# Rope scores of the sample sequences: one fp32 product a half becomes two fp32r products on stacked key parts

## The chip, the cores and the metric

The kernel runs on one core of a Trainium2 chip. The metric is the device time of one execution in microseconds (us). TensorE is shown as two rows, PE for the products and PEld for the loading of weights, which overlaps them. VectorE is DVE, ScalarE is ACT, GpSimd is POOL, SyncE is SP.

## What is computed

One step of a two-layer decoder for 256 prompt tokens and 8 sample sequences of 8 new tokens each. Layer 0 is a chunked gating mixer with a dense feed-forward part, layer 1 is latent attention (MLA) with a top-2-of-8 expert part. The change lies in the attention of the sample sequences. Each has 1024 past keys in 8 pages of 128 rows, found through a page table, and 8 new ones:

```python
past_c = cache_latent[page_table].reshape(n_seq, past_len, KV_RANK)      # 256 wide
past_kr = cache_krope[page_table].reshape(n_seq, past_len, D_ROPE)       # 64 wide
r = rsqrt(mean((c @ w_uk) ** 2) + EPS)                                   # per key and head
s = (einsum('bqhr,bkr->bhqk', q_abs, c) * r
     + einsum('bqhd,bkd->bhqk', q_rope, kr))
prob = softmax(where(kpos <= qpos, s * ATTN_SCALE, -inf))
o_lat = einsum('bhqk,bkr->bqhr', prob, c)
```

With 8 heads and 8 queries a sequence has 64 score rows. The second product, of `q_rope` with the rotary keys `kr`, is the rope score.

## The kernel before, in words

Each engine has a program of its own, written out by hand, and engines wait for one another on counters (semaphores). An engine carries out its instructions in the order written, so an instruction that waits holds up all behind it. The order is: layer 0, then the attention weights and queries, then the prompt's attention, then the eight sample sequences one after the other, then the output projection, the router and the experts.

Most products are made of fp32 values split in two fp32r parts: a high part (a copy into an fp32r tile) and a low part (the value less its high part). `products` at L1552 makes three products of them: high by high (L1556), high by low (L1557), low by high (L1558). The page transposes, the products with the probabilities, the rope scores and a few others are plain fp32 products.

The sample sequences are run by `over_sequences` (L399), which calls a body for b = 0, a loop of three rounds with two bodies each for b = 1 to 6, and a body for b = 7. Per page p of a sequence:

- TensorE (`seq_pe`, L1845) transposes the page's latent rows and rope rows into bank 4 or 5 (`page_tr`, L1820: L1825, L1826), one page ahead of the products.
- ScalarE (`evacuate_page`, L761) copies both out of the bank: the latent's high part (L764), and the rope keys as plain fp32 into `krT`, rows 0 to 63 (L765).
- VectorE (`page_low`, L1241) makes the latent's low part (L1244) and raises `pg_lo`. TensorE waits for it before the page's key products.
- TensorE makes the key products of the page, 12 of 512 columns (L1556 to L1558), ScalarE squares them (`key_squares`, L782), VectorE sums the squares (`key_sums`, L1255).

Page 7 has no transposition ahead of its products. After page 7, VectorE makes the reciprocal root of the sums (`rstd`, ten chained steps, L938 to L943) and spreads it (L1287). Meanwhile TensorE makes the latent scores (12 products of L1556 to L1558 with 64 rows), the scores of the new keys (L1883, L1886) and in between the rope scores (L1885), two products of 64 rows by 64 and 512 columns; ScalarE copies these three out (L799). Then TensorE transposes page 0 of the next sequence, waits for L1287, transposes the scales (L1894; ScalarE copies them at L804) and goes on with page 1's transposition and page 0's products of the next sequence. VectorE goes on with L1291, L1293, `page_low` of the next sequence's page 0, the scaled scores (L1302), `page_low` of page 1, the sum (L1306), `page_low` of page 2, the maximum (L1309), `key_sums` of page 0; ScalarE makes the exponential (L810), VectorE the scaling by the sum (L1315). The next body begins on VectorE with `pick_query` (L1234: L1236 to L1239), which picks the sequence's query columns and splits the latent ones, then `key_sums` of page 1, `page_low` of page 3 and so on. TensorE transposes the probabilities after page 2 (L1832) and multiplies them with the pages after page 3 (L1841). In sequence 0 VectorE also makes four low parts of the output weights (`wo_low`, L1260) between the pages.

`link` (L926) makes VectorE wait for the instruction that it just issued. GpSimd fetches the pages of a sequence two sequences ahead of need, as soon as their buffers are free. SyncE fetches weights; for the first expert units it waits for `sa_mm`, the latent scores of the last sequence (`sp.wait_ge(sa_mm, 2 * DEC_BATCH)`).

Of the kernel before, what the change touches and what calls it, by code (L numbers as in the profile page):

```python
# [4 lines left out]
P = 128  # L5
D_MODEL, SEQ, DEC_BATCH, DEC_SEQ = 1024, 256, 8, 8
PAST_LEN, PAGE = 1024, 128
D_GATE, N_GROUPS, N_HEADS = 2048, 8, 8
# [34 lines left out]
def yoco_step(nc, xp, xs_in, c_lat, c_kr, ptab, consts, cols, b_v, sgu_g, w_in, wsT, b_s, w_out,  # L43
              kv_lat_g, kr_g, qr_g, w_ckr, w_uk, w_ukT, w_uv, w_dq, w_uq, w_o, w_router,
              d_gu, d_down, m_un, f1_row, y_p, y_s, lat_p, kr_p, lat_s, kr_s, v_s):
    f32, f32r, i32 = mybir.dt.float32, mybir.dt.float32r, mybir.dt.int32
    ALU, ACT, AX = mybir.AluOpType, mybir.ActivationFunctionType, mybir.AxisListType.X
    MUL, ADD, SUB = ALU.mult, ALU.add, ALU.subtract
    ctx = ExitStack()
    with ctx:  # L50
# [22 lines left out]
        def area(kb, *shape, r=False):  # L73


            n = 1
            for s in shape:
                n *= s
            assert int(kb * 256) + n <= ARENA and kb * 32 == int(kb * 32)
            name = f"at{kb}_{n}" + ("_r" if r else "")  # L80
            if name not in placed:
                placed[name] = nc.alloc_sbuf_tensor_at(name.replace(".", "_"), [P, n], f32r if r else f32,
                                                       offset=slab_at + int(kb * 1024))
            v = placed[name][:, :]
            if len(shape) == 2:
                return v.rearrange("p (a b) -> p a b", a=shape[0])
            if len(shape) == 3:
                return v.rearrange("p (a b c) -> p a b c", a=shape[0], b=shape[1])
            if len(shape) == 4:
                return v.rearrange("p (a b c d) -> p a b c d", a=shape[0], b=shape[1], c=shape[2])  # L90
            return v
# [39 lines left out]
        qrS = area(32, DEC_BATCH, N_HEADS, DEC_SEQ)  # L131
# [21 lines left out]
        cTp = (area(34, 2, PAST_LEN, r=True), area(W_KB + 32, 2, PAST_LEN, r=True))  # L153
        wukp = (area(W_KB + 40, 2, N_HEADS * D_NOPE, r=True), area(0, 2, N_HEADS * D_NOPE, r=True))
        qabp = (area(24, 2, N_HEADS * DEC_SEQ, r=True), area(24.5, 2, N_HEADS * DEC_SEQ, r=True))
        krT = area(42.25, PAST_LEN)
        S = area(46.34375, NKEYS)
        stmp = area(52, NKEYS)
        Rs = area(56.25, NKEYS)
# [2 lines left out]
        qrb = area(26, N_HEADS * DEC_SEQ)  # L162
# [272 lines left out]
        mm = nc.tensor.matmul  # L435
# [111 lines left out]
        def _(act):  # L547
            A = nc.scalar.activation
# [212 lines left out]
            def evacuate_page(b, p):  # L761
                act.wait_ge(pg_tr, 8 * b + p + 1)
                k = bank[4 + p % 2]
                A(cTp[0][:, :, p * P:(p + 1) * P], k[:, 0:2 * P].rearrange("p (r q) -> p r q", r=2), ACT.Copy)  # L764
                A(krT[0:64, p * P:(p + 1) * P], k[0:64, 2 * P:3 * P], ACT.Copy).then_inc(pg_ev, 1)  # L765

            def evacuate_probs(b):
                act.wait_ge(st_tr, b + 1)
# [152 lines left out]
        def _(dve):  # L921
# [312 lines left out]
            def pick_query(b):  # L1234
                q = qaS[:, bass.ds(b, 1), :, :].rearrange("p a r q -> p (a r) q")
                CP(qab, q)  # L1236
                link(CP(qabp[0], q))
                TT(qabp[1], q, qabp[0].bitcast(f32), SUB)
                CP(qrb[0:64], qrS[0:64, bass.ds(b, 1), :, :].rearrange("p a h q -> p (a h q)")).then_inc(q_picked, 1)  # L1239

            def page_low(b, p):  # L1241
                c = slice(p * P, (p + 1) * P)
                dve.wait_ge(pg_ev, 8 * b + p + 1)
                TT(cTp[1][:, :, c], bank[4 + p % 2][:, 0:2 * P].rearrange("p (r q) -> p r q", r=2),  # L1244
                   cTp[0][:, :, c].bitcast(f32), SUB).then_inc(pg_lo, 1)

# [13 lines left out]
                TT(wo_parts(n)[1][:, k:k + 2, :], weights(IT_WO + n)[:, k:k + 2, :],  # L1260
                   wo_parts(n)[0][:, k:k + 2, :].bitcast(f32), SUB).then_inc(aw_lo, 1)

            SEQ_LINKS = 16
            seq_base = count[0]

            def seq_dve(b, par, kth, first):
# [266 lines left out]
        def _(pe):  # L1533
# [311 lines left out]
            def seq_pe(b, par, kth, first):  # L1845
                if first:
                    pe.wait_ge(pg_first[par], 64 * kth + 64)
                    page_tr(b, par, 0)
                    page_tr(b, par, 1)
                for p in range(N_PAGES):  # L1850
                    if p == 1:
                        pe.wait_ge(pg_ready[par], 192 * kth + 192)
                    if 0 < p < N_PAGES - 1:
                        page_tr(b, par, p + 1)
                    pe.wait_ge(pg_lo, 8 * b + p + 1)
                    if not (first and p < 2):
                        pe.wait_ge(kk_sq, 8 * b + p - 1)
                    if not first and p == 0:
                        pe.wait_ge(sb_ev, 3 * b)
                    if not first and p == 1:  # L1860
                        pe.wait_ge(rr_ev, 2 * b)
                    if first and p < 2:
                        pe.wait_ge(o_lo, 6 + 2 * p)
                    for hf in range(2):
                        for r in range(2):
                            i = products(bank[2 * (p % 2) + hf][:, :], [x[:, r, p * P:(p + 1) * P] for x in cTp],
                                         [x[:, r, hf * 512:(hf + 1) * 512] for x in wukp], r == 0, r == 1)
                    i.then_inc(kk_mm, 1)
                    if p == 2 and not first:
                        probs_tr(b - 1)  # L1870
                    if p == 3 and not first:
                        outputs_mm(b - 1, 1 - par)
                pe.wait_ge(q_picked, b + 1)
                if not first:
                    pe.wait_ge(so_done, b)
                for n in range(2):
                    for r in range(2):
                        i = products(bank[6 + n][0:64, :], [x[:, r, :] for x in qabp],
                                     [x[:, r, n * 512:(n + 1) * 512] for x in cTp], r == 0, r == 1)
                    i.then_inc(sa_mm, 1)  # L1880
                pe.wait_ge(kk_sq, 8 * b + 7)
                for r in range(2):
                    mm(bank[5][0:64, 384:448], qab[:, r, :], cTn[:, r, SEQ:NTOK], start=(r == 0), stop=(r == 1))  # L1883
                for n in range(2):
                    mm(bank[n][0:64, :], qrb[0:64, :], krT[0:64, n * 512:(n + 1) * 512], start=True, stop=True).then_inc(sb_mm, 1)  # L1885
                mm(bank[5][0:64, 448:512], qrb[0:64, :], krTn[0:64, SEQ:NTOK], start=True, stop=True).then_inc(sb_mm, 1)  # L1886
                if not is_last(b):
                    pe.wait_ge(pg_first[1 - par], 64 * (kth + par) + 64)
                    page_tr(b + 1, 1 - par, 0)
                pe.wait_ge(s_const, 32)  # L1890
                pe.wait_ge(kk_rstd, b + 1)
                for n in range(2):
                    for p in range(4 * n, 4 * n + 4):
                        i = T(rr_bank(p), sksb[:, p, :], ident)  # L1894
                    i.then_inc(rr_tr, 1)
                if not is_last(b):
                    pe.wait_ge(sb_ev, 3 * b + 3)
                    pe.wait_ge(ss_a, 3 * b + 1)
                    page_tr(b + 1, 1 - par, 1)
# [229 lines left out]
```

## Time and profile before

| | us |
|---|---|
| median of 3 runs | 1796.74 |
| lowest and highest | 1795.12 and 1800.05 |
| the profiled execution | 1800.11 |
| its span, first to last instruction | 1798.3 |

| engine | busy us | share of the span |
|---|---|---|
| PE | 1696.1 | 94% |
| PEld | 1419.0 | 79% |
| DVE | 1244.5 | 69% |
| ACT | 960.9 | 53% |
| POOL | 83.6 | 5% |

Times in the views are counted from the start of the span. The mean granted clock of TensorE is 0.981 of full speed. A matmul's row lasts until its modelled end and overlaps the next one, so what a product costs in a row of them is the distance from start to start. An idle time in brackets names what ended it.

### The profile page before, as it was taken

The page shows a single profiled execution, that of the slowest core. Times are in us where ns is not written, and L with a number is a line of the kernel's source. Part 1 is how long each engine was busy: PE and PEld are TensorE (multiplying, and loading weights), DVE is VectorE, ACT ScalarE, POOL GpSimd, SP SyncE. Part 2 cuts the span into 40 slices and gives each one's busy share as a digit, 9 for nine tenths or more (in the row PEclk, how much of TensorE's full clock was granted, in tenths as well). Part 3 has the DMA queues.
Part 4 walks back from the last instruction along what each step waited for, and adds up shares of the span by engine and source line. Part 5 has one row for each costly group of instructions (what it writes and reads, how often), then busy time and mean ns, then how long its engine had stood idle before and what let it go on. Part 6 is the DMA issues. An engine that isn't in the chain of part 4 may idle for free.

```text
span 1798.3 us, 24541 instructions
## 1 busy us (share of the span) xinstructions
PE 1696.1 (94%) x8758; PEld 1419.0 (79%) x8758; DVE 1244.5 (69%) x1621; ACT 960.9 (53%) x1195; POOL 83.6 (5%) x152
## 2 busy tenths in 40 slices
PE   7999999999988899999997899999999999999994
PEld 6698989989875667777775788888888888888883
DVE  5467365553368675555636888889898888898884
ACT  5343243332344464444433577677777777777772
POOL 0000000000001101221101000000000000000001
PEclk9999999999989999999998999999999999999997
DMA  8442433344313001111015599899999989899993
GB/s 316 132 129 79 155 117 141 141 141 147 111 60 120 22 9 30 44 44 29 29 48 223 211 352 379 346 372 373 341 381 339 386 345 379 343 379 350 381 368 107
DMA packets 73932, 377.81 MB, mean 210 GB/s; under 512 B 8528, under 2 KB 19040, under 8 KB 36800
## 3 DMA queue, kind: packets, MB, share of 16 engines
q1 hardware_dynamic: 64256, 351.82, 51.8%
q0 software_dynamic: 6720, 16.15, 3.0%
q10 hardware_dynamic: 2880, 8.83, 1.2%
q8 instruction: 48, 0.79, 0.2%
q14 instruction: 28, 0.23, 0.0%
HBM read 368.23 MB, written 8.54 MB: 210 GB/s over the span
## 4 chain that ended last, share of the span: by engine, by line
issue 47%; PE 39%; DVE 9%; ACT 2%; DMA 1%; POOL 0%; DVEq 0%; SPq 0%; POOLq 0%; ACTq 0%; PEldq 0%
PE bank L1556 11%; PE bank L1558 11%; PE bank L1557 11%; PE bank L1841 2%; DVE sks L1255 1%; ACT at L782 1%; PE bank L1761 1%; PE bank L1651 1%; DVE rs_t L941 0%; DVE rs_t L942 0%; DVE st L1309 0%; PE bank L1894 0%; PE bank L1786 0%; DMA at<-in_w_in 0%; DMA at<-expert_rows,row_i 0%
## 5 line engine op out<-in xcount | busy, mean ns | idle before, releaser
L1556 PE MATMUL bank<-at_r,at_r 128*128 128x512 f32 (+3 forms) x2076 | 760.9, 367 | 21.2 <-PE bank L1558 9.2
L1558 PE MATMUL bank<-at_r,at_r 128*128 128x512 f32 (+3 forms) x2076 | 748.5, 361 | 0.0
L1557 PE MATMUL bank<-at_r,at_r 128*128 128x512 f32 (+3 forms) x2076 | 747.9, 360 | 0.0
L1334 DVE TENSOR_TENSOR at_r<-at,at_r 128x2048 fp32r<-128x2048 f32 x264 | 597.1, 2290 | 80.1 <-ACT at_r L822 75.0
L822 ACT ACTIVATE at_r<-at 128x2048 fp32r<-128x2048 f32 x264 | 496.3, 1913 | 1.5 <-PE bank L1558 1.3
L1556 PEld LDWEIGHTS bank<-at_r,at_r 128*128 128x128 f32 (+1 forms) x2076 | 388.5, 187 | 83.1 <-issue 16.9
L1558 PEld LDWEIGHTS bank<-at_r,at_r 128*128 128x128 f32 (+1 forms) x2076 | 388.3, 187 | 54.9
L1557 PEld LDWEIGHTS bank<-at_r,at_r 128*128 128x128 f32 (+1 forms) x2076 | 389.3, 188 | 50.6
L952 DVE TENSOR_TENSOR at_r<-at,at_r 128x2048 fp32r<-128x2048 f32 x56 | 128.1, 2290 | 104.7 <-ACT at_r L579 104.6
L579 ACT ACTIVATE at_r<-at 128x2048 fp32r<-128x2048 f32 x57 | 109.1, 1914 | 136.8 <-PE bank L1558 89.2
L1255 DVE TENSOR_REDUCE sks<-at 128x8 f32<-128x1024 f32 x64 | 77.8, 1216 | 79.1 <-ACT at L782 79.1
L782 ACT ACTIVATE at<-bank 128x512 f32<-128x512 f32 x128 | 69.4, 594 | 94.7 <-PE bank L1558 84.1
L1556 PE MATMUL bank<-at_r 128*128 128x512 f32 x256 | 105.5, 412 | 7.9 <-DVE at_r L1244 7.8
L863 ACT ACTIVATE at_r<-bank 128x256 fp32r<-128x256 f32 x88 | 34.0, 387 | 147.2 <-PE bank L1992 147.2
L1558 PE MATMUL bank<-at_r 128*128 128x512 f32 x256 | 100.4, 392 | 0.0
L1557 PE MATMUL bank<-at_r 128*128 128x512 f32 x256 | 99.9, 390 | 0.0
L875 ACT ACTIVATE at<-bank 128x256 f32<-128x256 f32 x88 | 33.9, 385 | 65.6 <-PE bank L1558 65.6
L1556 PEld LDWEIGHTS bank<-at_r 128*128 128x128 f32 x256 | 48.1, 188 | 20.7 <-DVE at_r L1244 11.1
L1558 PEld LDWEIGHTS bank<-at_r 128*128 128x128 f32 x256 | 48.0, 188 | 10.9
L1557 PEld LDWEIGHTS bank<-at_r 128*128 128x128 f32 x256 | 48.3, 189 | 8.2
L1431 DVE TENSOR_TENSOR at_r<-bank,at_r 128x256 fp32r<-128x256 f32 x88 | 36.9, 419 | 18.6 <-ACT at_r L863 18.6
L1098 DVE TENSOR_TENSOR at<-bank,at 128x320 f32<-128x320 f32 x22 | 10.8, 490 | 55.1 <-PE bank L1558 55.1
(315 smaller groups left out, 1342.9 us busy)
## 6 DMA issues: line engine op xcount, KB each, us to landing
at<-in_m_un SPq DMA_DIRECT2D x264, 1024.0 KB, 4.8
at<-in_d_gu SPq DMA_DIRECT2D x22, 1024.0 KB, 4.9
at<-in_w_in SPq DMA_DIRECT2D x16, 1024.0 KB, 6.3
at<-in_d_down SPq DMA_DIRECT2D x11, 1024.0 KB, 4.9
at<-in_w_out SPq DMA_DIRECT2D x8, 1024.0 KB, 5.0
at<-in_c_lat POOLq DMA_DIRECT2D x64, 128.0 KB, 2.3
at<-in_w_o SPq DMA_DIRECT2D x2, 2048.0 KB, 10.3
expert_rows<-at ACTq DMA_DIRECT2D x8, 512.0 KB, 8.8
```

The lines of the kernel that those rows point to most:

```text
L579: A(dense_high_part[h], raw[i], ACT.Copy).then_inc(u_hi, 1)
L782: i = A(sjunk[:, 4 * hf:4 * hf + 4, :], bank[2 * (p % 2) + hf].rearrange("p (h d) -> p h d", h=4), ACT.Square)
L822: A(high_part[hi_slot[q]], raw[raw_slot[q]], ACT.Copy).then_inc(u_hi, 1)
L863: A(hmT[0][:, j % 2, :, :], bank[4 + j % 2][:, 0:2 * P].rearrange("p (k s) -> p k s", k=2), ACT.Copy).then_inc(e_trd, 1)
L952: TT(low_part[i], raw[i], dense_high_part[h].bitcast(f32), SUB).then_inc(u_lo, 1)
L1255: RED(sks[:, p, :], sjunk, AX, ADD).then_inc(kk_red, 1)
L1334: TT(low_part[raw_slot[q]], raw[raw_slot[q]], high_part[hi_slot[q]].bitcast(f32), SUB).then_inc(u_lo, 1)
L1431: TT(hmT[1][:, j % 2, :, :], bank[4 + j % 2][:, 0:2 * P].rearrange("p (k s) -> p k s", k=2), hmT[0][:, j % 2, :, :].bitcast(f32), SUB).the ...
L1556: mm(out, xh, wh, start=first, stop=False)
L1557: mm(out, xh, wl, start=False, stop=False)
L1558: return mm(out, xl, wh, start=False, stop=last)
L1841: mm(o, Cpg[par][:, p, r * P:(r + 1) * P], PT[:, p, :], start=(p == 0), stop=False)
```

## The change

`krT`, the transposed rope keys in fp32, becomes `krp`, an fp32r tile of the same size and place. ScalarE's copy writes its rows 0 to 63 with the high part. VectorE's `page_low` first writes the low part into rows 64 to 127 of the same columns. `pick_query` still copies the rope query as fp32 (`qrb`, for the new keys), and now also makes its high part twice, in rows 64 to 127 and in rows 0 to 63 of `qrp[0]`, with a `link`, and its low part in `qrp[1]`. So one fp32r product over 128 rows gives high query by high key plus high query by low key, and a second one over 64 rows adds low query by high key. The number of links in a sequence goes from 16 to 17.

```diff
-        krT = area(42.25, PAST_LEN)
+        krp = area(42.25, PAST_LEN, r=True)
+        qrp = [area(k, N_HEADS * DEC_SEQ, r=True) for k in (25.5, 25.75)]
...
-                A(krT[0:64, p * P:(p + 1) * P], k[0:64, 2 * P:3 * P], ACT.Copy).then_inc(pg_ev, 1)
+                A(krp[0:64, p * P:(p + 1) * P], k[0:64, 2 * P:3 * P], ACT.Copy).then_inc(pg_ev, 1)
...
-                CP(qrb[0:64], qrS[0:64, bass.ds(b, 1), :, :].rearrange("p a h q -> p (a h q)")).then_inc(q_picked, 1)
+                qr = qrS[0:64, bass.ds(b, 1), :, :].rearrange("p a h q -> p (a h q)")
+                CP(qrb[0:64], qr)
+                CP(qrp[0][64:P], qr)
+                link(CP(qrp[0][0:64], qr))
+                TT(qrp[1][0:64], qr, qrp[0][0:64].bitcast(f32), SUB).then_inc(q_picked, 1)

             def page_low(b, p):
                 c = slice(p * P, (p + 1) * P)
                 dve.wait_ge(pg_ev, 8 * b + p + 1)
+                TT(krp[64:P, c], bank[4 + p % 2][0:64, 2 * P:3 * P], krp[0:64, c].bitcast(f32), SUB)
                 TT(cTp[1][:, :, c], bank[4 + p % 2][:, 0:2 * P].rearrange("p (r q) -> p r q", r=2),
                    cTp[0][:, :, c].bitcast(f32), SUB).then_inc(pg_lo, 1)
...
-            SEQ_LINKS = 16
+            SEQ_LINKS = 17
...
                 for n in range(2):
-                    mm(bank[n][0:64, :], qrb[0:64, :], krT[0:64, n * 512:(n + 1) * 512], start=True, stop=True).then_inc(sb_mm, 1)
+                    c = slice(n * 512, (n + 1) * 512)
+                    mm(bank[n][0:64, :], qrp[0], krp[:, c], start=True, stop=False)
+                    mm(bank[n][0:64, :], qrp[1][0:64], krp[0:64, c], start=False, stop=True).then_inc(sb_mm, 1)
```

## Rows read from the trace of the kernel before

**Rows 1.** Busy time by stretch: us, busy by engine, granted clock, DMA share, GB/s.
```profile
626.00:924.00 298.00, 287.76 (x1504) 221.97 (x1505) 175.49 (x332) 134.55 (x325) 55.89 (x104) 1.00 0.11 31
1000.00:1798.00 798.00, 767.00 (x3472) 629.27 (x3470) 672.81 (x519) 557.07 (x479) 5.69 (x6) 0.98 0.90 346
```
**Rows 2.** Timeline of SyncE's DMA queue: start, us, queue, line, what.
```profile
920.72 178.98 SPq L468 DMA_DIRECT2D at<-in_m_un  x42
```
**Rows 3.** Waits of PE, 640 to 960: us in total, times, longest.
```profile
PE bank L1556 <- DVE at_r L1244: 6.9, 11, 1.3
PE bank L1894 <- DVE at L1287: 2.6, 8, 0.7
```
**Rows 4.** Timeline of PE at the end of sequence 3: start, us, line, what.
```profile
770.80 1.93 PE L1885 MATMUL bank<-at,at 64*64 64x512 f32 x4
772.57 0.27 PE L1886 MATMUL bank<-at,at 64*64 64x64 f32 x2
773.60 1.04 PE L1894 MATMUL bank<-K,at 128*64 128x128 f32 x8 [0.28 <-DVE at L1287]
```
**Rows 5.** The chain of work, same place, in order of time: start, us, what.
```profile
768.89 1.23 DVE sks L1255
773.03 0.44 DVE at L1287
```
**Rows 6.** Timeline of DVE and PEld at the same turn.
```profile
770.60 0.23 DVE L941 TENSOR_TENSOR rs_t<-sks 128x64 f32<-128x64 f32 x1
770.86 0.22 DVE L942 SCALAR_TENSOR_TENSOR rs_t<-rs_t,rs_m 128x64 f32<-128x64 f32 x1
773.50 0.22 DVE L1291 TENSOR_TENSOR at<-bank,at 64x64 f32<-64x64 f32 x1
774.22 0.42 DVE L1244 TENSOR_TENSOR at_r<-bank,at_r 128x256 fp32r<-128x256 f32 x1
774.77 0.19 PEld L1556 LDWEIGHTS bank<-at_r 128*128 128x128 f32 x1
```
**Rows 7.** Timeline of DVE and PE from page 2 to page 3 of sequence 4.
```profile
779.38 0.42 DVE L1244 TENSOR_TENSOR at_r<-bank,at_r 128x256 fp32r<-128x256 f32 x1 [1.64 <-ACT at L765]
783.81 0.29 DVE L1238 TENSOR_TENSOR at_r<-at,at_r 128x128 fp32r<-128x128 f32 x1
784.02 0.18 DVE L1239 COPY at<-at 64x64 f32 x1
784.12 1.20 DVE L1255 TENSOR_REDUCE sks<-at 128x8 f32<-128x1024 f32 x1
785.25 0.41 DVE L1244 TENSOR_TENSOR at_r<-bank,at_r 128x256 fp32r<-128x256 f32 x1
785.71 0.50 PE L1556 MATMUL bank<-at_r 128*128 128x512 f32 x1 [0.55 <-DVE at_r L1244]
786.05 0.39 PE L1557 MATMUL bank<-at_r 128*128 128x512 f32 x1
```
**Rows 8.** Timeline at the products of page 7 of sequence 3.
```profile
764.20 0.41 DVE L1244 TENSOR_TENSOR at_r<-bank,at_r 128x256 fp32r<-128x256 f32 x1
764.66 0.19 PEld L1556 LDWEIGHTS bank<-at_r 128*128 128x128 f32 x1
764.82 0.39 PE L1556 MATMUL bank<-at_r 128*128 128x512 f32 x1
765.05 0.39 PE L1557 MATMUL bank<-at_r 128*128 128x512 f32 x1
```
**Rows 9.** Timeline at another turn, from sequence 2 to 3.
```profile
736.38 0.42 DVE L1244 TENSOR_TENSOR at_r<-bank,at_r 128x256 fp32r<-128x256 f32 x1
737.25 0.19 PEld L1556 LDWEIGHTS bank<-at_r 128*128 128x128 f32 x1 [0.39 <-issue]
```
**Rows 10.** Timeline of sequence 0: page 4's low part, and the stall at page 7.
```profile
639.13 0.42 DVE L1244 TENSOR_TENSOR at_r<-bank,at_r 128x256 fp32r<-128x256 f32 x1 [1.00 <-ACT at L765]
651.93 0.50 PE L1556 MATMUL bank<-at_r 128*128 128x512 f32 x1 [1.33 <-DVE at_r L1244]
```

## The prediction
> **What bounds the kernel now.** I read the busy time by stretch first. In the eight sample sequences (626 to 924 us) TensorE is busy for 288 of 298 us at full granted clock, and in the expert stage (from 1000 us) for 767 of 798 us; VectorE has 176 and 673 us [rows 1]. So time that TensorE gains or loses in the sequences moves the end, unless a transfer had a start of its own. It has none: the first expert weights are fetched at 920.72 us, when the last sequence's latent scores are done (the gate is in the code), so the expert stage moves as a block [rows 2]. The waits of TensorE from 640 to 960 us are then the places to look at: two kinds, both on VectorE. It waits for the low part of a page (L1244) 11 times, 6.9 us in all, and for the spread key scales (L1287) 8 times, 2.6 us [rows 3]. The first kind is four times in sequence 0 and once in each of the other seven, the second is once in every sequence. I call them B (page 3 of a sequence, for the seven) and A (the turn from the scores to the next sequence).
>
> **TensorE's gain, and where it goes.** The two rope products of a sequence are now four records, one pass each, from 770.80 to the next product at 772.57: 1.77 us [rows 4]. Afterwards they are four fp32r products of 512 columns; those start 0.23 us apart (764.82 to 765.05) [rows 8]: 0.92. The gain is 0.85 us a sequence, 6.8 in eight. It lies just ahead of A. There TensorE already stands idle for 0.28 us until L1287 [rows 4], and the chain of waits shows what L1287 hangs on: the key sums of page 7 (from 768.89), the ten small steps of the reciprocal root, the copy at 773.03 [rows 5]. That chain starts at the products of page 7 and touches nothing that the change makes faster. TensorE comes 0.85 us earlier and waits 0.85 us longer: I cost the gain at **nothing**, all eight times. If the new products were no faster than the old ones, the sum below would be the same for that reason. That ScalarE's score copies end earlier with them can bring VectorE's next step forward by hundredths of a microsecond (L1291 already starts at 773.50, with L1287 ended at 773.47 [rows 5, 6]); I leave it out.
>
> **What VectorE gets.** Eight times a sequence, page_low has one more subtraction ahead of the one that is waited for: 64x128 out of PSUM. Its length lies between the 64x64 one (0.22, L1291) and the 128x128 one (0.29, L1238) [rows 6, 7], and as a row's columns set it, I take 0.29. pick_query has two more copies of 64x64 (0.18 each, as L1239) and one more subtraction (0.22). What these take up on the engine depends on the spacing. Independent neighbours in this trace overlap: the page's subtraction starts at 785.25, though the key sums from 784.12 run 1.20 us, to 785.32, and L1239 starts 0.08 before L1238 ends [rows 7]. Chained ones start 0.03 after the end (770.60 with 0.23, then 770.86) [rows 6]. The new subtraction and one of the copies write partitions 64 to 127. All neighbouring VectorE writes around here start at partition 0, so no row shows whether the overlap outlives a change of the first partition. Ends: with overlap a subtraction adds 0.21; without, 0.29 + 0.03 = 0.32, and 0.10 more where an instruction ran just ahead of it (its 0.07 of overlap lost, 0.03 gained as gap): 0.42. Below nothing is excluded, since all this is added work. I take the dear end: the overlapping rows all lack the one thing that is new here, and an engine that must wait for its former instruction is spaced as the chained rows are.
>
> The Trainium skill (VectorE: DVE Perf Modes, section "Two Vector instructions with no wait between them") has a rule for this: an instruction whose output starts in another 32-partition quadrant than the last one into the same memory is held until every earlier Vector instruction has finished. By it the new write and the one behind it are both held, which is the dear end; without it the cheap end holds. No run here shows it yet.
>
> **Where that lands, by the dear end (cheap end in brackets).**
> B. After a sequence's turn, page_low(2) starts when ScalarE hands over the page (779.38, after 1.64 idle) and the score maximum, the exponential, the scaling and pick_query follow it in line, then the key sums and page_low(3), which releases TensorE at 785.71 [rows 7]. page_low(2): 0.32 [0.21]. pick_query: three spacings of 0.21, of which the old copy's first was 0.10 (784.02 to 784.12), and the last subtraction with 0.14: 0.21 x 3 + 0.14 - 0.10 = 0.67 [0.45]. page_low(3) right behind the key sums: 0.42 [0.21]. TensorE already waits there for 0.55, so nothing covers it: 1.41 [0.87] in each of seven sequences.
> C. Page 7 has no transpose ahead of its products, which gives a margin that the others have not: L1244 ends at 764.61, the weight load follows at 764.66, the products at 764.82 [rows 8]. With 0.42 more the load comes at 765.08. From a load that waited it takes 0.34 to the second product (785.71 to 786.05 [rows 7]): 765.42 against 765.05, 0.37 [0.16], seven times. The other pages have a transposition of the next page ahead of their products, and more margin with it.
> A. page_low(0) of the next sequence ends at 774.64, TensorE's load comes at 774.77 [rows 6]. With 0.32 and 0.05 to the load it is 775.01: 0.24. Four of the seven turns are like that, 0.96 in all [0.13 each, 0.52]. At the other three TensorE comes late enough, as at 737.25, with 0.39 of issue time, where L1244 ended at 736.80 [rows 9].
> Sequence 0. It starts with page_low(0): 0.32. Later VectorE sets the pace, with four stalls of TensorE from page 4 (L1244 at 639.13, behind an idle wait) to page 7 (1.33 us, to 651.93) [rows 10]. Followed page by page: page 4 starts from ScalarE's copy, itself 0.32 late, and ends 0.64 late. Page 5 comes behind a weight split that started from the key sums of page 2, again 0.32 late: 0.32 + 0.42 = 0.74. Page 6 comes behind these in one run: 0.74 + 0.42 = 1.16. Page 7 starts anew from the key sums of page 4, which hang on page 5: 0.74 + 0.42 = 1.16 [0.63].
> **Sum**: 1.16 + 7 x (1.41 + 0.37) + 0.96 = 14.6 us [0.63 + 7 x 1.03 + 0.52 = 8.4]. pick_query of sequence 0 costs nothing: VectorE is idle behind it until the key squares of page 0. ScalarE's copy into the new tile has the same shape as before. The profiled execution took 1800.11 us (span 1798.3), which would become 1814.7. The median shown, 1796.74, lies 3.4 us under it, so I forecast 1796.74 + 14.6 = **1811.3 us**.
>
> **The rivals.**
> Overlap goes on: the cheap end, 8.4 us, 1805.1. For it: every free pair of rows overlaps. Against: none of them changes partitions. 0.27.
> The writes across partitions are dearer than any row: 0.1 more on each of some six instructions on the path (one in page_low(2), three in pick_query, one each at pages 3 and 7), seven times, 4.2 us: 1815.5. 0.10. That the change doesn't do what it says (the fp32r products being no faster) gives no time of its own, as said above.
> The gain comes through (the other side): at A the release that the profile names would have to be wrong and the reciprocal root be done before TensorE arrives; it decides from 0.6 us of chain less (0.85 minus 0.28). If the VectorE work were also hidden, it is 1796.74 - 6.8 = 1789.9; if not, the dear end less 6.8, 1804.5, which the range holds. Against: all eight waits at A name L1287 [rows 3], and TensorE starts 0.13 behind its end. 0.03.
> Both hidden, nothing moves (1796.7): the waits at B would have to end on ScalarE; against it, the trace names VectorE for them [rows 3, 7]. 0.05.
>
> **How the numbers follow.** The forecast has 0.55. About 0.3%, 5.4 us, is what a measurement of this kernel can tell from no change. Slower by more than that: the forecast 0.55, the dearer case 0.10, and 0.22 of the 0.27 for the cheap end, which lies only 3.0 us above the line: 0.87. Within: the other 0.05 of the cheap end and the 0.05 where nothing moves: 0.10. Faster: 0.03. The range runs from the cheap end less 2 us of spread between runs (1803) to the dearer case (1816); left out are about 0.10 below it and 0.05 above.
>
> **What would show it.** Right: four products in about 0.92 us where L1885 was; the wait at A for L1287 grown from 0.28 to about 1.1; the wait at B from 0.55 to near 2.0 [0.55 + 0.87 = 1.4 by the cheap end]; a new wait of the products of page 7 on page_low; the new subtraction starting after the end of the instruction ahead, not before. Wrong: if page_low's pair starts 0.21 apart, the cheap end holds; if the wait at A stays at 0.3 us, the gain came through; if B stays at 0.55, VectorE was not what released it.

## The result and the profile after

| | us |
|---|---|
| before, beside it | 1795.93 (1793.3 to 1800.05) |
| after, median of 4 runs | 1824.12 (1821.71 to 1828.92) |
| ratio | 1.0155 [1.0140, 1.0171] |
| profiled execution after, its span | 1823.93, 1822.2 |

The change costs 28 us, where the prediction had 14.6. The sign and the place are as forecast; half of the size is not. I read the trace after in the order of the prediction.

First the waits of TensorE from 640 to 960 us, which answer [rows 3] (what waited, for whom: us in total, times, longest):

```profile
PE bank L1562 <- DVE at_r L1250: 16.6, 10, 1.9
PE bank L1902 <- DVE at L1293: 4.4, 8, 0.9
```

L1562 is the first key product (L1556 before), L1250 the latent low part (L1244 before), L1902 the transposed scales and L1293 their spreading (L1894 and L1287 before). The wait for the low part grew from 6.9 to 16.6 us, as B was to; the wait at A only from 2.6 to 4.4. These two rows give 11.5 us more waiting, or 12.2 with the 0.72 us at page 4 of sequence 0, a wait that now ends ahead of the window (at 636.32). That is not 28.

VectorE ahead of page 3 of sequence 3 (start, us, line, what; in brackets the idle time before it):

```profile
744.82 0.42 DVE L1250 TENSOR_TENSOR at_r<-bank,at_r 128x256 fp32r<-128x256 f32 x1
745.16 1.27 DVE L1315 TENSOR_REDUCE st<-at 64x1 f32<-64x1088 f32 x1
...
749.93 0.19 DVE L1242 CAST at_r<-at 64x64 fp32r x1
750.13 0.19 DVE L1243 CAST at_r<-at 64x64 fp32r x1
750.35 0.22 DVE L1244 TENSOR_TENSOR at_r<-at,at_r 64x64 fp32r<-64x64 f32 x1
750.50 1.20 DVE L1261 TENSOR_REDUCE sks<-at 128x8 f32<-128x1024 f32 x1
751.73 0.28 DVE L1249 TENSOR_TENSOR at_r<-bank,at_r 64x128 fp32r<-64x128 f32 x1
752.03 0.42 DVE L1250 TENSOR_TENSOR at_r<-bank,at_r 128x256 fp32r<-128x256 f32 x1
```

L1249 is the new subtraction. The key sums end at 751.70 and L1249 starts at 751.73, 0.03 behind; L1250 starts 0.30 after it, 0.02 behind its end. The overlap is lost on both sides of the write into partitions 64 to 127, while L1315, with no change of partitions, still starts 0.08 ahead of the end of L1250. That is the dear end, row by row (0.29 + 0.03 = 0.32 forecast, 0.30 here). By the Trainium skill (VectorE: DVE Perf Modes, section "Two Vector instructions with no wait between them") both are held instructions; the trace agrees.

TensorE at the same place, the answer to the stall in [rows 7]:

```profile
750.29 0.27 PE L1832 MATMUL bank<-K,at 128*64 128x128 f32 x1
752.50 0.80 PE L1562 MATMUL bank<-at_r 128*128 128x512 f32 x1 [1.94 <-DVE at_r L1250]
753.10 0.63 PE L1563 MATMUL bank<-at_r 128*128 128x512 f32 x1
753.52 0.63 PE L1564 MATMUL bank<-at_r 128*128 128x512 f32 x1
...
756.02 0.40 PE L1564 MATMUL bank<-at_r 128*128 128x512 f32 x1
```

The wait is 1.94, forecast 1.96. What the prediction did not have is behind it: the products start 0.43 us apart instead of 0.23, up to 756.02. Eight steps take 3.52 us here; at the pace of [rows 7] and [rows 8] (0.34, then seven times 0.23) they take 1.95. The difference is 1.6 us.

The busy time by stretch says why. Columns are us, busy by engine (PE, PEld, DVE, ACT, POOL), granted clock, DMA share, GB/s:

```profile
622.00:944.00 322.00, 298.28 (x1503) 228.58 (x1504) 201.61 (x421) 135.17 (x325) 55.77 (x104) 0.97 0.10 29
672.00:674.00 2.00, 2.00 (x11) 1.63 (x10) 1.85 (x3) 0.90 (x4) 0.00 (x0) 1.00 0.00 0
710.00:712.00 2.00, 1.02 (x4) 0.83 (x5) 1.50 (x4) 1.74 (x5) 0.00 (x0) 0.89 0.00 0
712.00:714.00 2.00, 2.00 (x6) 1.61 (x5) 1.31 (x3) 0.36 (x2) 0.00 (x0) 0.50 0.00 0
752.00:756.00 4.00, 3.50 (x8) 2.82 (x9) 2.36 (x5) 1.89 (x6) 0.00 (x0) 0.57 0.00 0
943.00:951.00 8.00, 6.63 (x20) 5.04 (x21) 4.92 (x9) 2.63 (x6) 0.00 (x0) 0.57 0.56 231
```

The granted clock is 0.97 over the sequences, where [rows 1] have 1.00. It falls to 0.50, the lower of the two levels (1.2 GHz in place of 2.4), right behind the wait at B in sequences 2 to 7, for some 3.5 us each time, and once more at the last turn (943 to 951). Behind the same wait in sequence 1 (1.93 us, before 671.52) it stays at 1.00: 672 to 674.

**The sum of the two traces.** The spreading step (L1287 before, L1293 after) comes once in a sequence; from one to the next is a period. Before, it runs from 660.15 to 923.13 in seven periods of 37.34 to 37.84 us; after, from 657.36 to 943.12. There the first period, without a fall of the clock, is 1.83 longer; the other six are 3.32 to 3.70 longer, 3.49 in the mean. So VectorE's waits cost 1.83 a sequence and a half-clock stretch another 1.66, near the 1.6 read from the products. Page 0 of sequence 0 waits 0.29 longer and the rest of that sequence is 0.84 longer. VectorE: 0.29 + 0.84 + 7 x 1.83 = 13.9 us. Clock: 6 x 1.66 = 10.0, and 2.6 at the last turn (from the transposed scales to the tenth product behind them 3.93 us before, 6.57 after). Together 26.5. The two spans differ by 23.9: the profiled execution of before came to its sequences 3.9 us later, ahead of all that was changed, and 1.3 us are left over behind the last turn.

The rope products, which answer [rows 4]:

```profile
735.55 0.45 PE L1892 MATMUL bank<-at_r,at_r 128*64 128x512 f32 x1
735.93 0.45 PE L1893 MATMUL bank<-at_r,at_r 64*64 64x512 f32 x1
736.31 0.44 PE L1892 MATMUL bank<-at_r,at_r 128*64 128x512 f32 x1
736.68 0.44 PE L1893 MATMUL bank<-at_r,at_r 64*64 64x512 f32 x1
737.05 0.33 PE L1894 MATMUL bank<-at,at 64*64 64x64 f32 x2
...
738.36 1.03 PE L1902 MATMUL bank<-K,at 128*64 128x128 f32 x8 [0.51 <-DVE at L1293]
```

They take 1.50 us (735.55 to 737.05) instead of 1.77, at full granted clock: they start 0.38 apart and not 0.23. The gain is 0.27 a sequence where I had 0.85. The wait at A takes it up, as forecast, only smaller: 0.51 here.

### The profile page after: what moved, and what is told of

The parts are those of the page before. It is cut to its first block, busy times and chain, and to the rows that moved or that the text cites. A ratio compares the mean times of both kernels' runs of the same rounds, so it can differ in the third digit from the quotient of the medians.

```text
span 1822.2 us, 24635 instructions
## 1 busy us (share of the span) xinstructions
PE 1707.4 (94%) x8758; PEld 1425.4 (78%) x8758; DVE 1270.5 (70%) x1709; ACT 961.0 (53%) x1195; POOL 83.4 (5%) x152
## 4 chain that ended last, share of the span: by engine, by line
issue 47%; PE 38%; DVE 10%; ACT 3%; DMA 1%; POOL 0%; DVEq 0%; SPq 0%; POOLq 0%; ACTq 0%; PEldq 0%
PE bank L1562 11%; PE bank L1564 10%; PE bank L1563 10%; PE bank L1847 2%; ACT at L783 1%; DVE sks L1261 1%; PE bank L1767 1%; DVE at_r L1250 1%; PE bank L1657 1%; PE bank L1902 1%; DVE rs_t L942 0%; DVE rs_t L943 0%; DMA at<-expert_rows,row_i 0%; DVE st L1315 0%; DMA at<-in_w_in 0%
## 5 line engine op out<-in xcount | busy, mean ns | idle before, releaser
L1562 PE MATMUL bank<-at_r,at_r 128*128 128x512 f32 (+3 forms) x2076 | 761.6, 367 | 21.5 <-PE bank L1564 9.3
L1562 PEld LDWEIGHTS bank<-at_r,at_r 128*128 128x128 f32 (+1 forms) x2076 | 388.3, 187 | 84.0 <-issue 17.0
L1562 PE MATMUL bank<-at_r 128*128 128x512 f32 x256 | 111.1, 434 | 19.2 <-DVE at_r L1250 18.5
L1564 PE MATMUL bank<-at_r 128*128 128x512 f32 x256 | 103.5, 404 | 0.0
L1563 PE MATMUL bank<-at_r 128*128 128x512 f32 x256 | 103.5, 404 | 0.0
L1562 PEld LDWEIGHTS bank<-at_r 128*128 128x128 f32 x256 | 50.5, 197 | 36.0 <-DVE at_r L1250 25.4
L1564 PEld LDWEIGHTS bank<-at_r 128*128 128x128 f32 x256 | 50.2, 196 | 11.6
L1563 PEld LDWEIGHTS bank<-at_r 128*128 128x128 f32 x256 | 50.9, 199 | 8.8
```

The costliest lines, as they stand in the source:

```text
L1562: mm(out, xh, wh, start=first, stop=False)
L1563: mm(out, xh, wl, start=False, stop=False)
L1564: return mm(out, xl, wh, start=False, stop=last)
```

## The experiments

Ratios are to the kernel before on the same chip, with 95% intervals. My theory after reading the trace: the added VectorE work costs the forecast 14 us by longer waits, and the longer wait at B brings the granted clock down, which costs the rest. Rivals: the new products themselves lower the clock or cost time; the lost overlap alone is the cause; the half clock is chance and has no part.

### e5_vector_only and e6_products_only: one half of the change each

e5 keeps the new VectorE work and makes the old fp32 products (on the high key part alone). e6 makes four fp32r products of the high parts and leaves out all of the new VectorE work, so the low parts are missing.

```diff
 e5_vector_only, against after
-                    mm(bank[n][0:64, :], qrp[0], krp[:, c], start=True, stop=False)
-                    mm(bank[n][0:64, :], qrp[1][0:64], krp[0:64, c], start=False, stop=True).then_inc(sb_mm, 1)
+                    mm(bank[n][0:64, :], qrb[0:64, :], krp[0:64, c].bitcast(f32), start=True, stop=True).then_inc(sb_mm, 1)
 e6_products_only, against after
-                TT(krp[64:P, c], bank[4 + p % 2][0:64, 2 * P:3 * P], krp[0:64, c].bitcast(f32), SUB)
...
-                    mm(bank[n][0:64, :], qrp[0], krp[:, c], start=True, stop=False)
-                    mm(bank[n][0:64, :], qrp[1][0:64], krp[0:64, c], start=False, stop=True).then_inc(sb_mm, 1)
...
+                    mm(bank[n][0:64, :], qrp[0][0:64], krp[0:64, c], start=True, stop=True)
+                    mm(bank[n][0:64, :], qrp[0][0:64], krp[0:64, c], start=True, stop=True).then_inc(sb_mm, 1)
...
```

> All of VectorE's new work, and the old fp32 rope products on the query and the high key part (the low key part is left out of the scores, and the high and low query parts are not used). Theory (TensorE's gain at the scores, 0.27 us a sequence as the changed kernel shows, is lost in the wait for the key scales): the wait at the turn goes back to about 0.25 us, everything else is as in the changed kernel, 27 to 28 us over the kernel before. Rival (the gain counts): 2 us more than that, 30 us.

> Only TensorE's side: four fp32r products of 64 rows on the high query and high key parts in place of the two fp32 ones, and none of VectorE's new work (the low parts are left out of the scores, pick_query makes one high copy in place of the plain one). Theory (the gain is lost in the wait for the key scales): products 0.23 us apart, the wait at the turn grows from 0.28 to about 1.1 us, the time stays within 0.2% of the kernel before, if the clock doesn't fall at that longer wait; where it does, up to 1.7 us for each of the seven turns, 10 us over. Rival (the gain counts): 7 us under the kernel before.

e5: 1821.93 us, ratio 1.0132 [1.0104, 1.0160]. e6: 1795.71 us, 0.9998 [0.9983, 1.0013]. Waits from 640 to 960 us, first e5, then e6:

```profile
PE bank L1562 <- DVE at_r L1250: 18.2, 13, 1.9
PE bank L1901 <- DVE at L1293: 2.7, 8, 0.7
```
```profile
PE bank L1898 <- DVE at L1289: 7.7, 8, 1.3
PE bank L1558 <- DVE at_r L1246: 6.4, 10, 1.2
```

The loss comes with VectorE's work: with the old products it stays, half-clock stretches included (behind B in six of seven sequences). The faster products alone move nothing that can be measured. In e6 they take 1.08 us (730.92 to 732.00) in place of 1.77, and the wait at A grows from 2.6 to 7.7 us, 0.64 a turn, which takes nearly the whole gain of 0.69. One of these waits, the first (0.82 us, to 657.07), is followed by half clock:

```profile
657.00:659.00 2.00, 1.93 (x11) 1.72 (x12) 1.05 (x4) 0.79 (x2) 0.00 (x0) 0.57 0.00 0
```

In e5 the wait at A is the old one again (2.7), the last turn included (0.67), and the clock does not fall there.

### e1_fill: the wait at B kept, TensorE kept busy in it

TensorE makes eight fp32r products ahead of page 3's, into a bank that is overwritten.

```diff
+                    if not first and p == 3:
+                        pe.wait_ge(kk_sq, 8 * b + p - 1)
+                        for _ in range(8):
+                            mm(bank[2][:, :], wukp[0][:, 0, 0:P], wukp[0][:, 0, 0:512], start=True, stop=True)
                     pe.wait_ge(pg_lo, 8 * b + p + 1)
```

> The changed kernel, and in the wait ahead of page 3 of sequences 1 to 7 TensorE makes eight fp32r products of 512 columns whose result is overwritten. Theory (the longer wait lets the granted clock fall): the wait keeps its end, the stretches at half clock behind it go, six times about 8 products that start 0.43 instead of 0.23 us apart, 1.6 us each: some 10 us less than the changed kernel, 17 to 19 us over the kernel before. Rival (VectorE's work alone is longer than the sum had it): nothing changes, 28 us over the kernel before.

1813.74 us, ratio 1.0083 [1.0066, 1.0100]. TensorE at page 3 of sequence 3, and its busy time over the sequences (columns as above):

```profile
752.62 0.27 PE L1832 MATMUL bank<-K,at 128*64 128x128 f32 x1
752.65 2.10 PE L1864 MATMUL bank<-at_r 128*128 128x512 f32 x8
754.84 0.50 PE L1562 MATMUL bank<-at_r 128*128 128x512 f32 x1
755.18 0.39 PE L1563 MATMUL bank<-at_r 128*128 128x512 f32 x1
```
```profile
640.00:920.00 280.00, 271.75 (x1418) 208.63 (x1418) 182.81 (x376) 120.83 (x291) 51.67 (x96) 1.00 0.10 29
```

The key products come as late as without the filling: 2.22 us after the last transposition starts (752.62 to 754.84), against 2.21 in the trace after (750.29 to 752.50). But the clock stays at 1.00 and they go on 0.23 apart. So useless products make the changed kernel 10 us faster. What is left, 14.9 us (0.0083 x 1797; by the interval 12 to 18), is the price of the waits alone, beside 14.6 forecast; the rest of the 28 is the clock.

### e2_delay and e8_delay3: the wait at B lengthened without the change

The kernel before, with six or three chained copies of 128x128 in pick_query, which nobody reads.

```diff
                 TT(qabp[1], q, qabp[0].bitcast(f32), SUB)
+                for _ in range(6):
+                    link(CP(scratch, qabp[0].bitcast(f32)))
...
```

> The kernel before, with its fp32 rope products and no writes to other partitions, and six chained copies of 128x128 in pick_query that nobody reads, 0.24 us each: 1.45 us more on VectorE ahead of page 3, and so a wait of 2.0 us there. Theory (a wait of that length lets the clock fall, whatever makes it): half clock behind page 3 in six or seven sequences, 7 x 1.45 + 10 = 20 us over the kernel before. Rival (the new products or the writes across partitions slow TensorE): full clock throughout, 7 x 1.45 = 10 us over.

> The kernel before with three chained copies of 128x128 in pick_query, 0.24 us each: a wait of about 1.3 us at page 3, between the 0.55 of the kernel before and the 2.2 of the one with six. If the clock falls only behind the longest waits: 7 x 0.75 = 5 us over the kernel before, at full clock. If the cost of the clock comes with any wait above the one before: 15 us over.

e2: 1821.6 us, ratio 1.0126 [1.0101, 1.0151]. e8: 1810.2 us, 1.0078 [1.0050, 1.0106]. Waits of e2, then of e8, from 640 to 960 us, and one stretch of e2 behind a wait at B:

```profile
PE bank L1559 <- DVE at_r L1247: 18.6, 11, 2.3
```
```profile
PE bank L1559 <- DVE at_r L1247: 11.7, 9, 1.5
```
```profile
676.00:680.00 4.00, 4.00 (x11) 3.15 (x12) 1.55 (x2) 1.65 (x6) 0.00 (x0) 0.57 0.00 0
```

Neither has an fp32r rope product or a write across partitions, and both show the half clock behind B: e2 in all seven sequences, e8 in every second one (four). This takes the new products and the writes across partitions out as a needed cause. e2 is near the 20 us of its theory (22.6 by the ratio). e8 (14.0 by the ratio) is near the dearer of its two cases, but with a fall behind only four of its seven waits it is neither.

### e3_same_rows: the added work without the change of partitions

The two new writes to partitions 64 to 127 go to scratch tiles in rows 0 to 63, and the first rope product uses 64 rows; high query by low key is left out. For the scratch tile VectorE also waits for its own low part of the page before.

```diff
-                TT(krp[64:P, c], bank[4 + p % 2][0:64, 2 * P:3 * P], krp[0:64, c].bitcast(f32), SUB)
+                if not (isinstance(b, int) and 8 * b + p == 0):
+                    dve.wait_ge(pg_lo, 8 * b + p)
+                TT(scratch[0:64], bank[4 + p % 2][0:64, 2 * P:3 * P], krp[0:64, c].bitcast(f32), SUB)
...
-                CP(qrp[0][64:P], qr)
+                CP(scratq[0:64], qr)
...
-                    mm(bank[n][0:64, :], qrp[0], krp[:, c], start=True, stop=False)
+                    mm(bank[n][0:64, :], qrp[0][0:64], krp[0:64, c], start=True, stop=False)
```

> The changed kernel, but the page's low rope part and the second copy of the query go to scratch in partitions 0 to 63 (the product of high query with low key is left out; the first product runs over 64 rows). The same number of VectorE instructions of the same size. Theory (an instruction whose output begins in other partitions waits for the one ahead of it to end): pairs start 0.21 instead of 0.30 us apart, the wait at page 3 falls from 1.93 to about 1.4 us, 7 x 0.8 = 5 to 6 us less, and if the clock then stays up another 10 less: 12 to 14 us over the kernel before. Rival (the spacing has nothing to do with the partitions): pairs stay 0.30 apart, 28 us over.

1813.91 us, ratio 1.0086 [1.0068, 1.0104]. VectorE's pair ahead of page 3 of sequence 3, then the waits from 640 to 960 us:

```profile
751.05 0.27 DVE L1252 TENSOR_TENSOR at_r<-bank,at_r 64x128 fp32r<-64x128 f32 x1
751.25 0.41 DVE L1253 TENSOR_TENSOR at_r<-bank,at_r 128x256 fp32r<-128x256 f32 x1
```

```profile
PE bank L1565 <- DVE at_r L1253: 13.0, 11, 1.5
PE bank L1905 <- DVE at L1296: 7.8, 8, 1.3
```

The pair starts 0.20 apart, and 751.05 is 0.07 ahead of the end of the key sums (751.12). The wait at B is 1.41, the cheap end of the prediction (0.55 + 0.87 = 1.42). So the lost overlap is worth 0.5 us there. The time is still 7 us above the cheap end's sum (0.0086 x 1797 = 15.5 against 8.4), since the half clock shows here too: behind B in three sequences, twice behind the wait at A (1.03 us to 698.14, 0.92 to 896.65), and at the last turn.

### e9_late_pick_after, e10_late_low, e4_late_both: all of the change's work, in another order

e9 puts pick_query behind page 3's low part in sequences 1 to 7. e10 writes the latent low part first and the rope low part second, with a counter of its own. e4 does both.

```diff
 e9_late_pick_after, against after
-                pick_query(b)
+                if first:
+                    pick_query(b)
...
                         page_low(b, p + 1)
+                    if not first and p == 2:
+                        pick_query(b)
 e10_late_low, against after
-                TT(krp[64:P, c], bank[4 + p % 2][0:64, 2 * P:3 * P], krp[0:64, c].bitcast(f32), SUB)
                 TT(cTp[1][:, :, c], bank[4 + p % 2][:, 0:2 * P].rearrange("p (r q) -> p r q", r=2),
                    cTp[0][:, :, c].bitcast(f32), SUB).then_inc(pg_lo, 1)
+                TT(krp[64:P, c], bank[4 + p % 2][0:64, 2 * P:3 * P], krp[0:64, c].bitcast(f32), SUB).then_inc(rb_done, 1)
...
```

> The changed kernel with all its instructions, but with pick_query put behind page 3's low part in sequences 1 to 7, where it stands ahead of it (749.13 to 750.50 us in the changed kernel's timeline, 1.37 us). If the wait at B is the only thing that pulls the clock down: the wait falls from 1.94 to about 0.57, as in the kernel before, the granted clock stays at 1.00 in sequences 1 to 7, and what remains of the change's cost is sequence 0 (1.2 us), page 7's products (up to 0.37 each) and the turns (up to 0.24 each), so about 1 to 5 us over the kernel before: ratio 1.001 to 1.003. Rival: the clock falls because of the new products or of the many small waits, wherever they are: half-clock stretches in most sequences remain, and the ratio is 1.006 or more.

> The changed kernel with the two writes of page_low swapped: the latent low part first, which TensorE's key products wait for, then the rope low part with a counter of its own, which only the next transposition into that bank and the rope products wait for. pick_query stays where the change has it. At page 3 TensorE should wait for 0.42 less, 1.5 us in place of 1.94; page 7 and the turns should lose their extra cost. VectorE's waits then cost 7 x (1.5 - 0.55) = 6.7 us over the kernel before. If the clock follows the length of this wait as in the runs with added copies (half-clock behind every second wait of 1.3 to 1.5 us, behind nearly all of 1.9 or more), about half of the sequences show a half-clock stretch, 1.7 us each: together 10 to 16 us over the kernel before, ratio 1.006 to 1.009. Rival: what matters is the length of the whole VectorE line and not when page 3's latent low part ends: wait and ratio as in the changed kernel, 1.015.

> The changed kernel in another order: page_low writes the latent's low part first and releases TensorE's products with it, the rope's low part comes second with a counter of its own, for which the page's transposition two pages on and the scores wait; pick_query of sequences 1 to 7 comes after page_low of page 3. Theory (the loss is where VectorE's new work stands, not what it is): the wait at page 3 falls to about 0.2 us, the clock stays up, the time is that of the kernel before or up to 4 us under it. Rival (the work costs wherever it stands): 10 us or more over the kernel before.

e9: 1804.92 us, ratio 1.0066 [1.0045, 1.0087]. e10: 1811.24 us, 1.0088 [1.0071, 1.0105]. e4: 1795.65 us, 0.9987 [0.9974, 1.0001]. TensorE at page 3 of sequence 3 in e9; then the waits of e10 and of e4 from 640 to 960 us:

```profile
747.09 0.50 PE L1565 MATMUL bank<-at_r 128*128 128x512 f32 x1 [0.66 <-DVE at_r L1250]
```
```profile
PE bank L1562 <- DVE at_r L1249: 13.3, 10, 1.5
PE bank L1903 <- DVE at L1293: 4.4, 8, 0.9
```
```profile
PE bank L1565 <- DVE at_r L1249: 5.2, 11, 1.0
PE bank L1906 <- DVE at L1296: 4.4, 8, 0.9
```

e10 came out as its expectation has it: 1.51 us at B and half clock behind five of seven. e9's wait (0.66 to 0.75 for 0.57) and clock (full behind every B, one half-clock stretch elsewhere, 831 to 835) did so too, but its time did not: 9.3 us over before by the medians (11.9 by the ratio) in place of 1 to 5, which is the size that its rival named (1.006 or more) without the half clock that the rival asks for. Its periods without the half-clock stretch are 38.18 to 38.43, 0.70 above those of before; with 1.1 for sequence 0 and 1.7 for the one stretch that makes 7.7 us. The remaining 1.6 (4.2 by the ratio) I cannot place; its profiled execution (1802.14) is the fastest of its four. Of that 0.70, page 7 takes 0.34 (763.56 to 764.36, less two steps of 0.23) and the wait at B 0.11 to 0.20; the rest I put down to the turns. In e4, with e10's swap added, the periods are 37.24 to 37.50, those of before. Together, in e4, the same instructions cost nothing that can be measured: the wait at B is 0.24 to 0.33, and the clock is 1.00 in sequences 1 to 7.

### e7_late_pick_before: the same move in the kernel before

```diff
-                pick_query(b)
+                if first:
+                    pick_query(b)
...
                         page_low(b, p + 1)
+                    if not first and p == 2:
+                        pick_query(b)
```

> The kernel before with its fp32 rope products, and pick_query of sequences 1 to 7 after page_low of page 3. Theory (what stands ahead of page_low of page 3 sets TensorE's wait there): the wait of 0.55 us goes to zero in seven sequences, 3 to 4 us under the kernel before, and so a little under the changed kernel in the same order. Rival (the wait hangs on ScalarE or on the key sums): no change.

1792.97 us, ratio 0.9980 [0.9966, 0.9994]: 3.6 us less than before, the fastest version here. Waits from 640 to 960 us:

```profile
PE bank L1897 <- DVE at L1290: 2.7, 8, 0.7
PE bank L1559 <- DVE at_r L1244: 1.6, 2, 1.3
```

The seven waits at B of [rows 3] are gone; the two left are in sequence 0. Their 7 x 0.55 = 3.9 us come through: the spreading steps run from 655.67 to 914.64, 37.0 us a period in place of 37.57, and the wait at A is the old one (2.7 for 2.6), since the chain that ends it moves forward too.

### e11_order: the rope products in another order

```diff
                     mm(bank[n][0:64, :], qrp[0], krp[:, c], start=True, stop=False)
+                for n in range(2):
+                    c = slice(n * 512, (n + 1) * 512)
                     mm(bank[n][0:64, :], qrp[1][0:64], krp[0:64, c], start=False, stop=True).then_inc(sb_mm, 1)
```

> The changed kernel with its four rope products in another order: both of 128 rows first, then both of 64 rows, where the change alternates them. If the alternation of 128 and 64 rows is what spaces them 0.38 apart, three distances become two of about 0.23 and one of 0.38, and the wait at the turn for the spread scales grows by about 0.3 us; the time stays as that of the changed kernel, about 1824 us. If a new weight load before every product is what costs, the order changes nothing: 0.38 three times.

1821.05 us in one run. TensorE at the end of sequence 2, then the waits:

```profile
734.97 0.68 PE L1892 MATMUL bank<-at_r,at_r 128*64 128x512 f32 x2
735.59 0.68 PE L1895 MATMUL bank<-at_r,at_r 64*64 64x512 f32 x2
736.20 0.32 PE L1896 MATMUL bank<-at,at 64*64 64x64 f32 x2
```
```profile
PE bank L1904 <- DVE at L1293: 6.6, 8, 1.2
```

Each pair takes 0.62 where two alternating ones take 0.76; the four take 1.23 us (734.97 to 736.20), not 1.50. So it is the change between 128 and 64 rows that costs. That it is not the change of weights by itself, e3 shows: there the weights alternate too, with 64 rows in all four, and they start 0.23 to 0.28 apart. The wait at A grows from 4.4 to 6.6, 0.28 a turn, which is the whole of the 0.27.

## Why the prediction was right and where it was wrong

**TensorE's gain at nothing: right in mechanism, mis-sized.** A takes up what the products save: 0.27 here, 0.55 in e11, 0.64 of 0.69 in e6. The term "four fp32r products 0.23 apart" was wrong: 0.38, 1.50 us in place of 0.92 (and 1.08 in e6, with 64 rows in all four). [rows 8] had products of one shape only, and I priced a row of two shapes from them. The sign "wait at A near 1.1" therefore failed (0.51), with no effect on the time.

**The lost overlap: right.** The dear end holds (0.30 spacing, L1249 behind the end of the key sums), and e3 gives the cheap end's wait when the partitions are kept.

**B: right as a wait, wrong as a price.** 1.94 forecast as 1.96. But each such wait costs 1.39 of waiting and, in six of seven sequences, 1.66 of half clock.

**C: right.** At page 7 of sequence 3 TensorE now waits:

```profile
770.52 0.39 PE L1564 MATMUL bank<-at_r 128*128 128x512 f32 x1
770.98 0.50 PE L1562 MATMUL bank<-at_r 128*128 128x512 f32 x1
771.31 0.39 PE L1563 MATMUL bank<-at_r 128*128 128x512 f32 x1
```

770.52 to 771.31 is 0.79, two steps of 0.23 would be 0.46: 0.33, forecast 0.37. **A and the rest of a period: about right.** 1.83 - 1.39 - 0.33 leaves 0.11; forecast 0.14 in the mean. **Sequence 0: right.** 1.13, forecast 1.16.

**The sum: wrong.** The waits come to 13.9 us by the traces and 14.9 by e1, for 14.6. The sum has no term for the granted clock, and that is what is missing: 10.0 us behind B and 2.6 at the last turn. "At full granted clock" [rows 1] was read as a property of these stretches; it was a property of stretches whose waits were as short as before. Nothing in the list of rivals asked what TensorE's clock does if B becomes 3.5 times as long, and so the range ended at 1816, with the writes across partitions as its dearest case. e1 (waits kept, idleness filled, 1813.74, inside the range) and e2 (waits made another way, 1821.6, outside it) show this to be the step that failed.

The Trainium skill has the effect (TensorE: Matmul & The Clock Gate, section "HAM oscillation — how this bites in real kernels"): a wait that comes back in every block of products can bring the clock down every time, so that each block starts slow. The traces here agree in kind: six of seven blocks, 1.66 us each. They do not agree in size: the waits of the page's case are waits for transfers of 3 to 5 us, those here 1.94 us, and the measurement decides. I had not asked it of the wait that the change lengthens.

Each count below is of the one profiled execution of its kernel.

| kernel | wait at B, us | half clock behind B, of 7 sequences |
|---|---|---|
| e4_late_both | 0.24 to 0.33 | 0 |
| before, e6_products_only | 0.55 to 0.62 | 0 |
| e9_late_pick_after | 0.66 to 0.75 | 0 |
| e3_same_rows | 1.41 to 1.46 | 3 |
| e8_delay3 | 1.33 to 1.54 | 4 |
| e10_late_low | 1.50 to 1.51 | 5 |
| after, e5_vector_only, e11_order | 1.92 to 1.94 | 6 |
| e2_delay | 2.12 to 2.33 | 7 |

What decides whether one given wait is followed by a fall stays open: sequence 1 of the kernel after had 1.93 us and no fall, and a wait of 1.52 us ahead of the sequences has none behind it in the kernel before (to 614.28) and has one in e2 (to 614.26). The table says how often, not why.

B is not the only such place. The falls behind A in e3 and e6 follow waits of 0.82 to 1.03 us. At the last turn the wait at A is 0.87 to 1.30 in the eight kernels with faster products, and in five of them the clock falls there or up to 1.4 us behind it (after, e3, e4, e10, e11); it is 0.67 in the five with the old products, and in none does it fall there. So the gain that A takes up may not have been free at the last turn; with one profiled execution of each, that is not shown. e7 and e9 have one fall each behind no wait at all: TensorE had been busy for 4.5 us with the products of the probabilities, of 64 columns (931.65 to 936.12, 826.60 to 831.08). None of the runs tells what these hang on.

## What to carry to other kernels

Price a longer wait of TensorE twice: the wait itself, and the products behind it at half clock; here the second (12.6 us) was nearly as large as the first (13.9). When work must be added on an engine that others wait for, put what is waited for first and the added work behind it: the same instructions cost 28 us in one order and nothing measurable in another. A saving just ahead of a wait goes into the wait; shortening the chain that another wait hangs on (e7) came through whole, 3.6 us.

## What the runs showed of the hardware that was not expected

- The granted clock falls to 0.50 (1.2 of 2.4 GHz) for some 3.5 us behind many, not all, of the waits of 1.3 to 2.3 us at B, in a stretch in which TensorE is otherwise busy almost throughout (298 of 322 us); eight overwritten products in each wait keep it at 1.00. Behind waits at A it fell after as little as 0.82 us (e6).
- fp32r products of 128 and 64 rows in turn start 0.38 us apart; of 64 rows alone 0.23 to 0.28. The load of the next weights then waits too:

```profile
735.93 0.13 PEld L1893 LDWEIGHTS bank<-at_r,at_r 64*64 64x64 f32 x1 [0.25 <-issue]
736.31 0.13 PEld L1892 LDWEIGHTS bank<-at_r,at_r 128*64 128x64 f32 x1 [0.25 <-issue]
```

It starts with its product, not ahead of it, where a load among products of one shape starts ahead of its product (726.49 for one at 726.72).

- A VectorE write that starts at partition 64 between writes that start at 0 loses the overlap on both sides: 0.30 us apart in place of about 0.21, 0.5 us in all at page 3 (1.94 against 1.41).
